# Norm sums moved a group on, range 2 moved ahead, diagonal attention steps joined, and a residual update by transfers, in a two-layer decoder trunk on eight cores

## The chip, the cores and the metric

The kernel runs on one Trainium2 chip, the same program on all 8 cores, each with its own sequence of 2048 tokens (batch 8). No core talks to another. The metric is the device time in microseconds of the slowest core, as the median of several executions. A core has TensorE (matrix products), VectorE and ScalarE (elementwise work), GpSimd (called POOL: elementwise work and DMA issues) and SyncE (DMA issues). TensorE's clock has two levels, 1.2 and 2.4 GHz; the profile gives the granted share of the higher one.

## The reference, cut to what matters

```python
# layer 0: retention (chunkwise), then a ConvFFN; layer 1: differential attention on shared K/V, then a ConvFFN
x = x + rms_norm(retention(rms_norm(x, g0), w_in, w_out), g1)
x = x + rms_norm(conv_ffn(rms_norm(x, g5), w_up0, conv0, w_down0), g7)
k, v = split(rms_norm(x, g2) @ w_kv)                       # 8 heads, 2 maps of 64 each
q = rms_norm(x, g3) @ w_q
a = softmax(q1 @ k1.T, causal) - lam * softmax(q2 @ k2.T, causal)
x = x + rms_norm(rms_norm(a @ v, g_sub) * (1 - lam0) @ w_out, g4)
x = x + rms_norm(conv_ffn(rms_norm(x, g6), w_up1, conv1, w_down1), g8)

def conv_ffn(xn, w_up, conv_w, conv_b, w_down):            # D 1024, F 2816
    h = causal_depthwise_conv3(xn @ w_up) + conv_b         # 2F wide
    g, u = split(h)
    return (silu(g) * u) @ w_down
```

The output is x, float32; matmuls take bf16 and add up in float32.

## The kernel before, in words

The residual stream x (1024 features by 2048 tokens, float32) stays in SBUF for the whole run, in four token ranges `xr[0..3]` of 512 tokens, each of 8 feature chunks of 128 partitions. Each engine has its own instruction stream, written out by hand in the order below; semaphores (`ev`, a planned count per event) order the streams against each other. An engine works strictly in its order, so an instruction that waits holds up all behind it. The stages are A (retention), W (its output projection), F0 (ConvFFN of layer 0), B (K, V and Q projections), At (attention), C (output projection of range 3), F1 (ConvFFN of layer 1).

**W** (class `Post`): for each range r, 8 groups `dc` of 16 matmuls (L728) into PSUM. ScalarE empties each group (L759) and squares it (L762); TensorE sums the squares over features with a matmul by ones (`pe_stat`, L748). At the end of a range ScalarE makes the scale, VectorE multiplies, and POOL and VectorE add the residual. In ranges 2 and 3 the pre-norm of F0 for ranges 0 and 1 is made beside it: ScalarE squares two chunks of x after each of the groups 0 to 3 (L1072), and TensorE sums them right after the same group (L974).

**F0, F1** (class `Ffn`): two halves `hf` of 1024 tokens. In a half, 22 steps `fc`: 32 matmuls with an up weight block `wu` (L1026; 512 KB in HBM, cast to bf16 by POOL's DMA into one of 4 buffers), the convolution on ScalarE and VectorE, and the product `mT` on POOL (L956). `load_first` issues the first three blocks ahead of the stage; block `fc + 3` is issued at step `fc` of POOL's stream, ahead of the product of that step. At the start of F0 POOL first adds the last range's residual (L796), at the start of F1 likewise (L1967). Then the down projection (L1038): 16 groups (dc, rr) of 22 matmuls, dc a feature chunk and rr one of the half's two ranges, with 8 weight blocks `wd` in 2 buffers; block dc is issued when group (dc - 2, 1) is done. The order is `self.groups` (rr inside dc), but in F1's second half the last four groups are (6, 0), (7, 0), (6, 1), (7, 1). ScalarE empties each group into `hb[rr]` (L1131) and squares it; TensorE sums the squares. When a range's 8 chunks are done, `act_post` makes the scale (L1158, L1160), VectorE multiplies (`dve_post`, L1177) and the residual is added, on VectorE where c % 3 == 2 (L1180), else on POOL (`pool_add`, L936). In F1's second half range 2's scale is made after group 14, and VectorE and POOL do range 2, then range 3. SyncE stores the results (`out_sp`, L2039): ranges 1 and 0 whole, ranges 2 and 3 in three pieces each.

**At**: units (r, h) of a query range and one of 8 heads, in order. A unit has 4r + 4 steps `kb`, one for each block of 128 keys. In a step TensorE makes two score matrices (L1742; a diagonal block first gets a mask matmul, L1739, and is narrower by 128 columns for each block that lies ahead of it), ScalarE takes the exponential (L1834), and TensorE adds probabilities times values (L1754). TensorE's stream for step s is: scores of s + 2, a filler if step s has one, values of s. Fillers (`fillers()`) are placed by step number: "q" and "c" (8 matmuls of a projection of the next or the last range, L1781), "t" (transposition of a finished unit's output, L1796), "cs" and "n" (a norm's sum). All use PSUM bank 7, so each waits until the one before is copied out (for "t" and "q" L1934 and L1937, for "c" L1945, on VectorE from range 1 on). VectorE's epilogue of a unit has three parts, at its second, third and fourth diagonal step (L1876 to L1897), then squares; the next unit's first values wait for it. In VectorE's stream the epilogue part of a step stands ahead of the copy of that step's filler. POOL makes the unit's inner norm (`unit`), and the sums of squares of the post-norms (`presum`). After "cs" VectorE normalizes the last range's projection, a chunk at each of 8 steps (`POST`, L1918).

## Time and profile before

| | us |
|---|---|
| three runs | 2293.66, 2299.86, 2550.24 |
| median of the runs | 2299.86 |
| the profiled execution | 2294.36 |
| its span, slowest core (core 3) | 2292.7 |
| spans of the 8 cores | 2279.2 to 2292.7 |
| TensorE busy | 2074.2 (90%) |
| VectorE, ScalarE, POOL busy | 1165.0, 1117.3, 812.5 |

All profile rows are of core 3. A busy share is an average over stages; what a change in a stage is worth is read from what ends the waits there. A matmul's end is modelled, and matmuls overlap, so starts are the better marks.

### The profile page before, as it was taken

The page shows a single profiled execution, that of the slowest core. Times are in us where ns is not written, and L with a number is a line of the kernel's source. Part 1 is how long each engine was busy: PE and PEld are TensorE (multiplying, and loading weights), DVE is VectorE, ACT ScalarE, POOL GpSimd, SP SyncE. Part 2 cuts the span into 40 slices and gives each one's busy share as a digit, 9 for nine tenths or more (in the row PEclk, how much of TensorE's full clock was granted, in tenths as well). Part 3 has the DMA queues.
Part 4 walks back from the last instruction along what each step waited for, and adds up shares of the span by engine and source line. Part 5 has one row for each costly group of instructions (what it writes and reads, how often), then busy time and mean ns, then how long its engine had stood idle before and what let it go on. Part 6 is the DMA issues. An engine that isn't in the chain of part 4 may idle for free.

```text
span 2292.7 us, 36112 instructions; the slowest of 8 cores (2279.2 to 2292.7 us)
## 1 busy us (share of the span) xinstructions
PE 2074.2 (90%) x11533; PEld 988.3 (43%) x11533; DVE 1165.0 (51%) x1897; ACT 1117.3 (49%) x1717; POOL 812.5 (35%) x824
## 2 busy tenths in 40 slices
PE   4789999999888999999999988798988999999994
PEld 1334444444333444444444444455554344434442
DVE  2455545442157751797144354645362776159813
ACT  3546656663344543444432364466776445334421
POOL 3334444432124330453130144353573443034313
PEclk7899999999999999999999998899999999999997
DMA  9113031221114453244523322122121344435533
GB/s 285 46 28 47 10 47 20 47 65 42 60 37 75 81 92 67 40 80 73 103 44 46 47 41 44 29 38 39 25 38 28 65 74 88 78 75 102 93 57 99
DMA packets 61988, 142.84 MB, mean 62 GB/s; under 512 B 3952, under 2 KB 18544, under 8 KB 61808
## 3 DMA queue, kind: packets, MB, share of 16 engines
q0 software_dynamic: 43584, 106.05, 28.0%
q1 hardware_dynamic: 18224, 34.47, 4.5%
q8 instruction: 102, 1.67, 0.3%
q14 instruction: 78, 0.64, 0.1%
HBM read 238.16 MB, written 8.39 MB: 108 GB/s over the span
## 4 chain that ended last, share of the span: by engine, by line
PE 75%; DVE 8%; issue 6%; ACT 4%; POOL 3%; DMA 3%; SPq 1%; DVEq 0%; POOLq 0%; ACTq 0%
PE psum L1026 21%; PE psum L1038 13%; PE psum L1754 5%; PE psum L728 5%; PE psum L437 4%; PE psum L411 4%; PE psum L424 4%; PE psum L1781 4%; PE psum L1534 3%; PE psum L1742 3%; PE psum L1523 2%; PE psum L974 1%; DVE hbf L1177 1%; DMA wu<-w_up 1%; PE psum L502 1%
## 5 line engine op out<-in xcount | busy, mean ns | idle before, releaser
L1026 PE MATMUL psum<-xnh,wu 128*128 128x512 bf16 x2816 | 616.9, 382 | 17.7 <-DMA wu<-w_up 15.9
L1026 PEld LDWEIGHTS psum<-xnh,wu 128*128 128x128 bf16 x2816 | 276.4, 98 | 357.1 <-issue 31.9
L1834 ACT ACTIVATE pT<-psum 128x1024 bf16<-128x1024 f32 (+1 forms) x320 | 271.0, 897 | 144.0 <-PE psum L1742 140.5
L1038 PE MATMUL psum<-mT,wd 128*128 128x512 bf16 x1408 | 316.9, 382 | 3.4 <-DMA wd<-w_down 3.4
L956 POOL TENSOR_TENSOR mT<-sgf,acc 128x1024 bf16<-128x1024 bf16 x88 | 192.9, 2192 | 326.7 <-DVE acc L1217 326.7
L1214 DVE SCALAR_TENSOR_TENSOR acc<-psum,small,acc 128x1023 f32<-128x1023 f32 x176 | 225.6, 1282 | 78.1 <-ACT acc L1115 68.8
L1115 ACT ACTIVATE acc<-psum,small 128x1022 f32<-128x1022 f32 (+1 forms) x176 | 210.2, 1202 | 102.8 <-PE psum L1026 76.5
L1217 DVE SCALAR_TENSOR_TENSOR acc<-psum,small,acc 128x1022 f32<-128x1022 f32 x176 | 225.6, 1282 | 18.4
L1038 PEld LDWEIGHTS psum<-mT,wd 128*128 128x128 bf16 x1408 | 138.3, 98 | 171.9 <-issue 10.0
L1754 PE MATMUL psum<-vaug,pT 128*128 128x129 bf16 x2176 | 192.8, 229 | 19.4 <-DVE of L1860 11.2
L1754 PEld LDWEIGHTS psum<-vaug,pT 128*128 128x128 bf16 x2176 | 137.8, 101 | 86.8 <-issue 71.6
L1131 ACT ACTIVATE hbf<-psum,small 128x512 f32<-128x512 f32 x64 | 44.0, 687 | 232.1 <-PE psum L1038 232.1
L411 PE MATMUL psum<-xn,wqk 128*128 128x512 bf16 x512 | 127.1, 389 | 18.4 <-DVE xn L622 9.0
L1120 ACT ACTIVATE sgf<-acc 128x1024 bf16<-128x1024 f32 x88 | 92.4, 1050 | 84.0 <-DVE acc L1217 82.4
L1177 DVE TENSOR_TENSOR hbf<-hbf,rstd_p 128x512 f32<-128x512 f32 x64 | 56.0, 911 | 151.5 <-ACT rstd_p L1160 151.5
L679 DVE SCALAR_TENSOR_TENSOR Sf<-Sf,psum 128x512 f32<-128x512 f32 x112 | 71.9, 684 | 120.1 <-PE psum L502 120.1
L437 PE MATMUL psum<-wvg,xn 128*128 128x512 bf16 x512 | 122.6, 383 | 7.0 <-ACT wvg L572 7.0
L424 PE MATMUL psum<-wvg,xn 128*128 128x512 bf16 x512 | 125.9, 391 | 3.0 <-POOL wvg L324 3.0
L1742 PE MATMUL psum<-qo,kTb 64*128 64x512 bf16 (+3 forms) x640 | 119.2, 368 | 8.3 <-ACT pT L1834 8.0
L728 PE MATMUL psum<-yT,wout 128*128 128x512 bf16 x512 | 121.0, 392 | 0.0
L1168 DVE SCALAR_TENSOR_TENSOR xnh<-x,small,rstd_f 128x512 bf16<-128x512 f32 x64 | 48.6, 827 | 117.5 <-ACT rstd_f L1090 117.5
L936 POOL TENSOR_TENSOR x<-hbf,x 128x512 f32<-128x512 f32 x48 | 70.8, 1488 | 95.9 <-DVE hbf L1177 95.9
(195 smaller groups left out, 2687.8 us busy)
## 6 DMA issues: line engine op xcount, KB each, us to landing
wu<-w_up POOLq DMA_DIRECT2D x88, 512.0 KB, 5.4
wd<-w_down POOLq DMA_DIRECT2D x32, 704.0 KB, 6.4
x<-xT SPq DMA_DIRECT2D x4, 2048.0 KB, 17.7
xs<-xT SPq DMA_DIRECT2D x4, 2048.0 KB, 8.7
ring<-b_w_q_blocks POOLq DMA_DIRECT2D x32, 256.0 KB, 3.9
ring<-b_w_out_blocks POOLq DMA_DIRECT2D x27, 256.0 KB, 3.8
wvg<-a_w_in POOLq DMA_DIRECT2D x6, 1024.0 KB, 11.9
ring<-w_k_blocks POOLq DMA_DIRECT2D x16, 256.0 KB, 4.4
```

Source lines behind the costliest of these rows:

```text
L411: m = pe.matmul(PS(qk_bank(u, j)), lhsT=wqk[0 if j < 2 else 1][:, kc, j % 2 * 128:(j % 2 + 1) * 128], rhs=xn_r[r][:, kc, :], start=(kc == ...
L424: m = pe.matmul(PS(0), lhsT=xn_r[g // 4][:, kc, g % 4 * 128:(g % 4 + 1) * 128], rhs=wvg[h % 2][0][:, kc, :], start=(kc == 0), stop=(kc == 7))
L437: m = pe.matmul(PS(1), lhsT=xn_r[g // 4][:, kc, g % 4 * 128:(g % 4 + 1) * 128], rhs=wvg[h % 2][1][:, kc, :], start=(kc == 0), stop=(kc == 7))
L728: m = pe.matmul(PS(self.bank(r, dc)), lhsT=lhsT(k, dc), rhs=rhs(k), start=(k == 0), stop=(k == self.nk - 1))
L956: pool.tensor_tensor(out=self.mT[:, fc, :], in0=self.sgf[fc % 2], in1=self.acc[fc % 2][1], op=ALU.mult).then_inc(*self.m.inc((hf, fc)))
L1026: m = pe.matmul(PS(bb + rr), lhsT=self.wu[ws][:, kc, j * 128:(j + 1) * 128], rhs=self.xnv(rr)[:, kc, :], start=(kc == 0), stop=(kc == 7))
L1038: m = pe.matmul(PS(self.dbank(i)), lhsT=self.wd[dc % 2][:, k, :], rhs=self.mT[:, k, rr * 512:(rr + 1) * 512], start=(k == 0), stop=(k == 21))
L1115: act.activation(out=self.acc[s][j][:, o:1024], in_=psum[:, bb * 512 + o:bb * 512 + 1024], func=AF.Identity, bias=self.cw(3, fcj), scale=s ...
L1214: dve.scalar_tensor_tensor(out=acc[:, 1:1024], in0=h[:, 0:1023], scalar=self.cw(1, fcj), in1=acc[:, 1:1024], op0=ALU.mult, op1=ALU.add).th ...
L1217: dve.scalar_tensor_tensor(out=acc[:, 2:1024], in0=h[:, 0:1022], scalar=self.cw(0, fcj), in1=acc[:, 2:1024], op0=ALU.mult, op1=ALU.add).th ...
L1754: mm = pe.matmul(ACC(i), lhsT=pT[s % 3][:, m, j * 128:(j + 1) * 128], rhs=vaug[kb // 4][:, kb % 4, h, :], start=(kb == 0 and i in (0, 3, 6 ...
L1834: act.activation(out=pT[s % 3][:, :, w:512], in_=psum[:, s % 2 * 1024:s % 2 * 1024 + 1024].rearrange("p (a b) -> p a b", a=2)[:, :, w:512] ...
```

## The change

In **W**, TensorE's sums for F0's pre-norm move from groups 0 to 3 to groups 1 to 4, each over the squares made after the group before.

In **F0 and F1**, `load_first` issues four up weight blocks instead of three, and POOL's first step issues none. In F1's second half the group order becomes dc 0 to 3 with both ranges, then (4 to 7, 0), then (4 to 7, 1); range 2's scale is made after group 12. Since all four late weights are then in use at once, blocks 6 and 7 get buffers of their own (`wdl`, in the space of the up weights, free by then), and POOL issues the blocks in the order 2, 3, 6, 7, 4, 5.

In **At**, the last two diagonal blocks of a unit become one step: 4r + 3 steps in a unit, 288 instead of 320 in all. The last block's scores stand beside the block before it in PSUM, one exponential covers both, and the two later parts of the epilogue follow each other. All fillers get new places.

At the **end**, SyncE stores `xr[3]` into the output as soon as stage C has finished it, early in F1. In F1 range 3 is no longer added on VectorE and POOL: VectorE multiplies, and POOL issues three DMAs that add `hb[1]` to what the output holds. Range 2 is stored in two pieces.

```diff
-                if r >= 2 and dc < 4:
-                    for c in (2 * dc, 2 * dc + 1):
+                if r >= 2 and 1 <= dc <= 4:
+                    for c in (2 * dc - 2, 2 * dc - 1):
...
-            self.order = [self.groups, self.groups if prev is None else self.groups[:12] + [(6, 0), (7, 0), (6, 1), (7, 1)]]
+            self.order = [self.groups, self.groups if prev is None else self.groups[:8] + [(dc, rr) for rr in range(2) for dc in range(4, 8)]]
...
+        def by_dve(self, r, c):
+            return c % 3 == 2 or (self.first and r == 3)
...
         def load_wd(self, pool, hf, dc):
+            if (hf, dc) in self.late:
+                pool.dma_start(out=self.wdl[dc - 6].rearrange("p a b -> p (a b)"), in_=w_down_r[self.l][dc]).then_inc(*self.wd_late[dc - 6].inc("late"))
+                return
...
-            for fc in range(3):
+            for fc in range(4):
                 self.load_wu(pool, 0, fc)
...
-                    if fc + 3 < 22:
+                    if fc + 3 < 22 and (hf, fc) != (0, 0):
                         self.load_wu(pool, hf, fc + 3)
...
-                for dc in range(2, 8):
+                if self.first and hf == 1:
+                    pool.wait_ge(self.up.sem, self.up[1, 21, 1])
+                for dc in (2, 3, 6, 7, 4, 5) if self.first and hf == 1 else range(2, 8):
                     self.load_wd(pool, hf, dc)
...
-                    if self.first and (hf, i) == (1, 14):
+                    if self.first and (hf, i) == (1, 12):
                         self.act_post(act, 1, 0)
...
+                self.dve_prs(dve, 3)
+                for c in range(8):
+                    dve.wait_ge(self.hb_c.sem, self.hb_c[1, c, 1])
+                    dve.tensor_tensor(out=self.hb[1][:, c, :], in0=self.hb[1][:, c, :], in1=self.rstd_p[1], op=ALU.mult).then_inc(*self.pn.inc((3, c)))
...
-    STEPS = [(r, h, kb) for r in RNG for h in range(8) for kb in range(4 * r + 4)]
+    STEPS = [(r, h, kb) for r in RNG for h in range(8) for kb in range(4 * r + 3)]
...
-            put(4 * h + 9, ("t", 0, h))
-        for c, p in enumerate((7, 10, 14, 16, 19, 23, 26, 30)):
+            put(3 * h + 7, ("t", 0, h))
+        for c, p in enumerate((6, 8, 9, 11, 12, 14, 17, 20)):
             put(p, ("q", c, 1))
...
-                put(S0[r] + n * (h + 1) + 6, ("t", r, h))
+                put(S0[r] + n * (h + 1) + (5 if r == 1 else 6), ("t", r, h))
...
-        places = {1: (7, 8, 12, 16, 20, 24, 28, 32, 36, 40, 44, 47, 50, 53, 56, 59, 61),
-                  2: (9, 12, 19, 24, 31, 36, 43, 48, 55, 60, 67, 72, 76, 80, 84, 87, 91)}
+        places = {1: (6, 7, 9, 11, 14, 16, 18, 21, 24, 28, 31, 35, 38, 42, 45, 49, 52),
+                  2: (9, 11, 16, 22, 27, 33, 38, 44, 49, 55, 60, 66, 70, 74, 77, 80, 84)}
...
+            parts = [(kb, w, w)] + ([(kb + 1, 128, 384)] if kb == 4 * r + 2 else [])
...
+            if kb == 4 * r + 2:
+                for m in range(2):
+                    mm = pe.matmul(ACC(6 + m), lhsT=pT[s % 3][:, m, 128:256], rhs=vaug[r][:, 3, h, :], start=False, stop=True, skip_group_check=True)
...
-            w = width(s)
+            w = width(s) if kb < 4 * r + 2 else 128
...
-            if j == 3:
-                dve.wait_ge(t_pv.sem, t_pv[s])
+            if j == 2:
                 dve.reciprocal(out=rcp[:, 6:8].rearrange("p (a b) -> p a b", b=1), in_=PS(6, 258, 0).rearrange("p (a b) -> p a b", b=129)[:, :, 128:129]).then_inc(*t_e.inc((u, "r2")))
...
+        sp.wait_ge(c3_xd.sem, c3_xd.total)
+        sp.wait_ge(c3_xp.sem, c3_xp.total)
+        sp.dma_start(out=outT_v[:, :, 1536:2048], in_=xr[3]).then_inc(*e_res.inc("out"))
...
+    def out_pool(pool):
+        pool.wait_ge(e_res.sem, e_res["out"])
+        for n, (c0, c1) in enumerate(ADDS):
+            pool.wait_ge(F1.pn.sem, F1.pn[3, c1 - 1])
+            pool.dma_start(out=outT_v[:, c0:c1, 1536:2048], in_=F1.hb[1][:, c0:c1, :], accum_op=ALU.add).then_inc(*e_add[n].inc("add"))
```

(`ADDS` is chunks 0 to 2, 3 to 5, 6 and 7. In range 3 of attention the "c" fillers move from steps 9, 16, 24, 32, 40, 48, 56, 64 to 9, 15, 24, 30, 38, 45, 53, 60 of the range.)

## Rows read from the trace of the kernel before

**Rows 1.** The page, part 4: the chain that ended last, by engine

```profile
PE 75%; DVE 8%; issue 6%; ACT 4%; POOL 3%; DMA 3%; SPq 1%; DVEq 0%; POOLq 0%; ACTq 0%
```

**Rows 2.** Busy time by stretch: us; per engine busy (count); clock, DMA share, GB/s

```profile
521.60:672.40 150.80, 129.92 (x565) 56.24 (x564) 43.36 (x47) 53.64 (x92) 30.78 (x23) 0.96 0.18 53
1301.00:1351.40 50.40, 41.53 (x365) 23.81 (x366) 27.37 (x106) 37.30 (x102) 19.09 (x29) 0.95 0.27 43
1351.40:1470.60 119.20, 97.11 (x777) 53.15 (x775) 63.08 (x210) 55.93 (x75) 55.22 (x63) 0.88 0.25 36
2264.00:2292.70 28.70, 0.59 (x3) 0.10 (x1) 20.16 (x18) 2.49 (x4) 17.73 (x12) 0.57 0.39 146
```

**Rows 3.** TensorE's waits, 560 to 700 us: total, times, longest

```profile
PE psum L974 <- ACT sqf L1072: 16.0, 8, 2.7
```

**Rows 4.** Timeline of TensorE, 575 to 645 us: start, length, line, [idle <-releaser]

```profile
591.66 5.30 PE L728 MATMUL psum<-yT,wout 128*128 128x512 bf16 x16
599.69 3.61 PE L728 MATMUL psum<-yT,wout 128*128 128x512 bf16 x16
```

**Rows 5.** Timelines of POOL and TensorE, 655 to 735 us

```profile
693.02 0.57 POOL L924 DMA_DIRECT2D wu<-w_up  x1
693.61 2.16 POOL L956 TENSOR_TENSOR mT<-sgf,acc 128x1024 bf16<-128x1024 bf16 x1
699.90 35.47 PE L1026 MATMUL psum<-xnh,wu 128*128 128x512 bf16 x153 [6.49 <-DMA wu<-w_up]
```

**Rows 6.** TensorE's waits, 1790 to 1810 us, and POOL's timeline there

```profile
PE psum L1026 <- DMA wu<-w_up: 5.3, 1, 5.3
...
1794.23 0.57 POOL L924 DMA_DIRECT2D wu<-w_up  x1
```

**Rows 7.** DMA issues, 2042 to 2048 and 2056 to 2060: KB, us to landing

```profile
outT<-x SPq DMA_DIRECT2D x1, 2048.0 KB, 7.6
wu<-w_up POOLq DMA_DIRECT2D x1, 512.0 KB, 10.0
...
wu<-w_up POOLq DMA_DIRECT2D x1, 512.0 KB, 5.1
```

**Rows 8.** TensorE's waits in attention, 1301 to 1752 us

```profile
PE psum L1796 <- DVE qo L1937: 12.1, 3, 5.4
PE psum L1754 <- DVE of L1860: 11.2, 15, 1.0
PE psum L1781 <- DVE qo L1934: 9.6, 6, 2.1
PE psum L1742 <- ACT pT L1834: 8.0, 20, 0.5
```

**Rows 9.** Timeline of TensorE at a unit's end in range 1

```profile
1383.31 3.11 PE L1781 MATMUL psum<-qo,ring 128*128 128x512 bf16 x8 [1.61 <-DVE qo L1934]
```

**Rows 10.** Timeline of VectorE: first and last of an epilogue's 14 operations

```profile
1657.98 0.18 DVE L1876 RECIPROCAL rcp<-psum 128x3 f32<-128x3 f32 x1 [5.39 <-PE psum L1754]
...
1661.42 0.35 DVE L1860 SCALAR_TENSOR_TENSOR of<-psum,rlm,of 128x128 f32<-128x128 f32 x1
```

**Rows 11.** Timeline of TensorE in the last down projection

```profile
2249.17 4.91 PE L1038 MATMUL psum<-mT,wd 128*128 128x512 bf16 x22 [1.78 <-DMA wd<-w_down]
```

**Rows 12.** Timelines of ScalarE, VectorE and SyncE, 2264 to 2290 us

```profile
2266.73 0.63 ACT L1160 ACTIVATE rstd_p<-rstd_p 128x512 f32<-128x512 f32 x1
2283.30 1.28 DVE L1177 TENSOR_TENSOR hbf<-hbf,rstd_p 128x512 f32<-128x512 f32 x2
2266.55 20.81 SPq L2039 DMA_DIRECT2D outT<-x  x6
```

**Rows 13.** DMA issues of the whole span: KB each, median us to landing

```profile
wd<-w_down POOLq DMA_DIRECT2D x32, 704.0 KB, 6.4
outT<-x SPq DMA_DIRECT2D x4, 768.0 KB, 3.5
outT<-x SPq DMA_DIRECT2D x2, 512.0 KB, 2.8
```

More of the change, by code:

```diff
@@ L846, in __init__ @@
             self.groups = [(dc, rr) for dc in range(8) for rr in range(2)]
[L847 removed]
+            self.order = [self.groups, self.groups if prev is None else self.groups[:8] + [(dc, rr) for rr in range(2) for dc in range(4, 8)]]
             hdr = [(hf, dc, rr) for hf in range(2) for dc, rr in self.order[hf]]
             wu_keys = [[(hf, fc) for hf, fc in hfc if fc % 4 == i] for i in range(4)]
[L850 removed]
+            self.late = [(1, 6), (1, 7)] if prev else []
+            wd_keys = [[(hf, dc) for hf in range(2) for dc in range(8) if dc % 2 == i and (hf, dc) not in self.late] for i in range(2)]
             self.wu_in = [ev_on(prev.wu_in[i], k) if prev else dma_ev(n + f"wu{i}_in", k) for i, k in enumerate(wu_keys)]
@@ L853, in __init__ @@
             self.first = prev is not None
+            self.wd_late = [ev_on(e_wo[i], ["late"]) for i in range(len(self.late))]
             self.sqk = [] if self.first else [(r, c) for r in (0, 1) for c in range(8)]
@@ L1053, in pe @@
                     dc, rr = self.order[hf][i]
-                    if rr == 0:
+                    if rr == 0 and (hf, dc) in self.late:
+                        pe.wait_ge(self.wd_late[dc - 6].sem, self.wd_late[dc - 6]["late"])
+                    elif rr == 0:
                         pe.wait_ge(self.wd_in[dc % 2].sem, self.wd_in[dc % 2][hf, dc])
@@ L1275, in ffn_memory @@
             wd=[buf(f"wd{l}{i}", wd + i * 5632, [22, 128], BF16) for i in range(2)],
+            wdl=[buf(f"wdl{l}{i}", wu + i * 5632, [22, 128], BF16) for i in range(2)],
             acc=[[buf(f"acc{l}{s}{j}", AC + (s * 2 + j) * 4 * KB, [1024], F32) for j in range(2)] for s in range(2)],
@@ L1736, in scores @@
             diag = kb >= 4 * r
+            parts = [(kb, w, w)] + ([(kb + 1, 128, 384)] if kb == 4 * r + 2 else [])
             if diag:
+                for n, (b, c, q) in enumerate(parts):
+                    for m in range(2):
+                        pe.matmul(PS(s % 2 * 2 + m)[:, c:c + 128], lhsT=ident_bf, rhs=maskneg, start=(n == 0), stop=False, skip_group_check=True)
+            for b, c, q in parts:
                 for m in range(2):
-                    pe.matmul(PS(s % 2 * 2 + m)[:, w:w + 128], lhsT=ident_bf, rhs=maskneg, start=True, stop=False, skip_group_check=True)
-            for m in range(2):
-                half = slice(m * 64, m * 64 + 64)
-                mm = pe.matmul(PS(s % 2 * 2 + m)[:, w:512], lhsT=kTb[half, h, kb * 128:(kb + 1) * 128], rhs=QO[r % 2][half, h, w:512],
-                               start=not diag, stop=True, skip_group_check=diag)
+                    half = slice(m * 64, m * 64 + 64)
+                    mm = pe.matmul(PS(s % 2 * 2 + m)[:, c:c + 512 - q], lhsT=kTb[half, h, b * 128:(b + 1) * 128], rhs=QO[r % 2][half, h, q:512],
+                                   start=not diag, stop=True, skip_group_check=diag)
             mm.then_inc(*t_st.inc(s))
@@ L1755, in values @@
                                start=(kb == 0 and i in (0, 3, 6)), stop=(kb == 4 * r + j), skip_group_check=True)
+            if kb == 4 * r + 2:
+                for m in range(2):
+                    mm = pe.matmul(ACC(6 + m), lhsT=pT[s % 3][:, m, 128:256], rhs=vaug[r][:, 3, h, :], start=False, stop=True, skip_group_check=True)
             mm.then_inc(*t_pv.inc(s))
@@ L2041, in out_sp @@
             sp.wait_ge(e.sem, e["out"])
+    def out_pool(pool):
[3 more added lines that the diff above has]
+            pool.dma_start(out=outT_v[:, c0:c1, 1536:2048], in_=F1.hb[1][:, c0:c1, :], accum_op=ALU.add).then_inc(*e_add[n].inc("add"))
+        for e in e_add:
+            pool.wait_ge(e.sem, e["add"])
     with st:
```

42 lines of the change are left out of this document (23 added, 19 removed).

## The prediction

> **What bounds the kernel now.** I read the page's chain of work first: TensorE holds 75% of the chain that ends last [rows 1], so a microsecond counts where TensorE waits or runs slowly, and in the stretch behind its last matmul. The table by stretches says where that is [rows 2]: the output projection of layer 0 (busy 129.9 of 150.8 us, granted clock 0.96), attention range 1 (TensorE busy 97.1 of 119.2 us, clock 0.88, the lowest), and the last 28.7 us, in which TensorE does 0.59 us of work. TensorE's waits name the causes: 16.0 us in eight waits for norm squares (L974 on L1072) [rows 3], 6.49 us in one wait for an up weight [rows 5]. The timeline shows that such a wait costs twice: the sixteen matmuls of L728 behind one take 5.30 us, where 3.61 us is usual [rows 4], because the granted clock falls to the lower of its two levels (1.2 of 2.4 GHz). The waits in attention are small and many, nearly all on VectorE [rows 8].
>
> **The change part by part.**
>
> *Norm sums a group on.* In ranges 2 and 3 of the projection TensorE sums the squares of the ConvFFN's pre-norm one group later. It waits today because ScalarE makes them only after it has emptied the same group; a group later it has had 3.61 us more, and the longest wait is 2.7 us [rows 3, 4]. The eight waits go: 16.0. With them go the slow groups: 5.30 - 3.61 = 1.7 us in the one shown; there are three (1.7, 1.7 and 1.1), 4 us together. ScalarE issues nothing new, and its six square buffers hold the two pairs that are now in flight. -20; bounds -16 (the waits alone) and -21.
>
> *A fourth up weight ahead, layer 0.* Up weight 3 is queued on POOL behind the residual adds, so it is issued at 693.02, and TensorE waits 6.49 us for it, until 699.90 [rows 5]. Issued ahead, it is there. Late next is weight 4: POOL does the product of step 0 (2.16 us) in the freed place, 693.0 to 695.2, and issues it then. It lands 5.1 us later if undisturbed [rows 7], or 6.9 at most, as the one of 693.02: at 700.3 to 702.1. TensorE, which starts the stage at 672.4, where the stretch of [rows 2] ends, and makes 32 matmuls of 0.217 us a step [rows 4], wants it at 700.2. So 0 to 1.9 us of wait remain, and the slow clock behind the wait (153 matmuls in 35.47 us, 2.3 over 0.217 each [rows 5]) mostly goes. -8; bounds -5 and -9.
>
> *The same in layer 1, with the early store of range 3.* The wait there is 5.3 us, for a load issued at 1794.23 [rows 6]. But SyncE now starts a 2 MB store as soon as POOL's last add of this range is done, at that same time, and weight 4 follows 2.2 us later. The trace has this pair: a load issued 2 us behind a 2 MB store landed in 10.0 us instead of 5.1 [rows 7]. So weight 4 lands at about 1806.4 where TensorE could use it at 1801.4, and a wait of 5 us stands one step later than the old one. 0; bounds -5 (the store hidden) and +2. The Trainium skill speaks against this part, too (DMA: Bandwidth & Descriptors, section "Issuing engines are not separate DMA queues": transfers of all issuing engines run on the same 16 DMA engines and interleave); by that rule the part brings 0, without it -5, and the 10.0 us agree.
>
> *Joined diagonal steps and the moved filler steps.* TensorE's instructions stay the same in number: four mask matmuls, four scores and six values stand in one step instead of two. ScalarE saves one short exponential in each of 32 units, off the path. The 20 waits for exponentials (8.0 us [rows 8]) shrink, I reckon by half. Against that, VectorE's epilogue is a chain of 3.8 us (1657.98 to 1661.77 [rows 10]) that starts behind the step before the joined one, and the next unit's values wait for its end: it is not shortened, and the step ahead, with two masks and two scores more, comes some 0.3 us later. Over 32 units I book this at 0; bounds -6 and +8.
> What the places do: in range 1 a unit's transposition stood at the third diagonal step, its copy out queued behind two thirds of the epilogue, and the next projection filler waited 1.61 us for that copy and then ran at the lower clock (3.11 us for eight matmuls, 0.39 each, against 0.23 in L728's 3.61) [rows 4, 9]. There are six such waits, 9.6 us [rows 8]. Now it stands at the second, behind one third (1.3 of the 3.8 us), and the way to the filler is one short step shorter, so some 0.65 us each is left: -6. The copy now delays the rest of the epilogue, some 0.45 us at each of six boundaries: +3. The clock of 0.88 costs range 1 14 us [rows 2]; the lows follow these waits, and I give half back: -7. Of the 12.1 us in three waits of a transposition for the filler before it [rows 8], the one of 2.0 us goes (two steps lie between now); the others come from VectorE's post-norm work, which moves along: -2. With -1 for eight steps fewer in range 0 I take -13. Bounds: -28 (all of range 1's clock, half of the waits) and +6 (nothing from the clock, the epilogue on the path).
>
> *Range 2 four groups in front.* The groups are the same 16. The wait of 1.78 us for a down weight [rows 11] is kept: the weight that takes over last has one group (4.91 us) between its buffer's release and its use, and needs about 6.4 us [rows 13]. Weights 3, 6 and 7 are now issued together, some 15 us of transfer with about 20 us until weight 4 behind them is wanted. 0; +5 if weight 4 is late. What it buys is VectorE: it works 20.2 us of the tail [rows 2], range 2's part first; now that part runs beside the last four groups, and range 3's starts when its scale is ready, at 2267.4 [rows 12].
>
> *The last range by accumulating transfers.* Today 25.3 us lie between that scale and the end of the span. After the change: eight multiplications with POOL idle, 0.68 each as in the pair at 2283.30, 5.5 us; three accumulating transfers, issued by POOL (0.6 us each) after the third, sixth and eighth; the last landing; and 2.9 us from there to the end, as today (last store issued at 2287.0, landed 2.8 us later [rows 12, 13]). No accumulate runs in the trace. Cheapest, the last one lands like the plain 512 KB store: 5.5 + 0.6 + 2.8 + 2.9 = 11.8, a gain of 13. Near it in kind is the casting load, which POOL issues too and which works on the data: 704 KB in 6.4 us and 512 KB in 5.1 [rows 7, 13], so 192 KB in 1.3 us, 150 GB/s, and 1.6 us ahead; the 2 MB take 14 us: 2.6 (three multiplications and the issue) + 1.6 + 14 + 2.9 = 21, a gain of 4. Dearest, half of that rate: 35, a loss of 10. I take -7, between cheapest and nearest.
> The Trainium skill (Collectives: The Full Stack, "Why ReduceScatter is half of AllGather") says that an adding transfer reads two sources and so reaches half a copy's rate; as an estimate with that page, half of the plain stores' 375 GB/s (768 KB in 3.5 us, 512 KB in 2.8) gives a tail of 18 us, a gain of 7, against 13 by the plain row, and no run here shows it yet.
>
> **Sum.** -20 - 8 + 0 - 13 + 0 - 7 = -48 on the profiled execution's 2294.36 us (span 2292.7): 2246 us, a ratio of 0.979. That execution lies 0.2% under the median of the runs shown, 2299.86.
>
> **The rivals.**
> *Attention gives nothing.* The epilogue chain is as long as before, and if the clock stays at 0.88 in range 1, the -13 becomes 0 to +6: 2259 to 2265. For it: the 3.8 us chain [rows 10]. Against it: the waits that the new places shorten [rows 8, 9].
> *The accumulating transfers are slow.* Tail +10 instead of -7: 2263; at half that rate again 28 us more, 2291. For it: no row shows one. Against it: plain stores land 768 KB in 3.5 us [rows 13].
> *Attention gives more*: -28, which gives 2231; with the store of layer 1 hidden, 2226.
> *Slower than before.* If at every unit end of ranges 1 to 3 TensorE waits for the two joined epilogue parts (1.6 us more) and then drops to the lower clock as at 1383.31 (1.2 us for the filler, some 0.5 for the values [rows 9]), a unit costs 3.3 us more, 24 units 79: -35 + 79 gives 2338. From 11 such units on the change brings nothing; from 25 (range 0 among them) it is slower by over 2%. Against it: the epilogue makes TensorE wait at unit ends already (15 waits on L1860, 11.2 us), and range 0, which has many of them, keeps 0.95 [rows 2, 8].
> *It does not do what it says*: weight 4 of layer 0 could be as late as weight 3 was; then -8 is -1, 2253.
>
> **How the numbers follow.** Forecast 0.60 (2235 to 2257 by its own bounds), attention gives nothing 0.15, slow transfers 0.12, attention gives more 0.08, slower 0.03, weight 4 late 0.02. Range 2225 to 2268: it takes in the rivals at 2253 to 2265 and the fast one; outside lie transfers still slower, the slower case and the far ends, under 0.2. A measurement of this kernel tells about 2% from no change, 46 us: 2249 against the profiled execution, 2254 against the median. Three quarters of the forecast lie below, 0.45, with the fast rival and 0.01 of the late weight 0.54. Within 2%: 0.43. Slower by over 2%: 0.03.
>
> **What would show it.** Right: no wait of L974 on L1072 in the projection, and no group of sixteen over 4 us in its ranges 2 and 3; a wait of at most 1.9 us for an up weight in layer 0, one of about 5 us in layer 1, a step later; waits on L1934's successor in range 1 under 1 us each, and a granted clock there of 0.93 or more; the last scale to the end in 16 to 20 us, the accumulating transfers landing in 3 to 9 us. Wrong: the projection gaining under 16; range 1 still at 0.88, or ranges 0 and 1 over 165 us (170 now); a transfer of over 15 us; a wait for down weight 4.

## The result, and the profile after

| | before | after |
|---|---|---|
| median of the runs compared | 2297.65 us | 2260.12 us |
| profiled execution, its span | 2294.36 us, 2292.7 | 2260.09 us, 2258.6 |
| ratio, 95% interval | | 0.9841, 0.9818 to 0.9863 |

In some executions, and in all of the first eight experiments below, one die ran at a lower granted clock: the medians and ratios leave such executions out, and those eight experiments are read on the other die, cores 4 to 7.

The change gains 38 us, 1.6%, on the medians and 34 us on the profiled execution, where 48 us were forecast for it: inside the range, within 2%, not in the class to which I gave the larger chance. By stages (from the first instruction of one to the first of the next, median of the eight cores, in the two profiled executions) the gain and the forecast stand like this:

| stage | before | after | difference | forecast |
|---|---|---|---|---|
| output projection, layer 0 | 150.8 | 127.0 | -23.7 | -20 |
| ConvFFN 0, first five steps | 42.7 | 35.7 | -7.0 | -8 |
| attention range 0 | 48.9 | 60.0 | +11.1 | -1 |
| attention range 1 | 119.3 | 107.4 | -12.0 | -10 |
| attention ranges 2 and 3 | 130.5, 151.5 | 131.3, 150.0 | -0.7 | -2 |
| ConvFFN 1, first five steps | 42.8 | 42.6 | -0.2 | 0 |
| last matmul to the end | 28.7 | 26.5 | -2.2 | -7 |

The other stages differ by 1 us or less each. So two terms hold the miss: range 0 of attention is 12 us behind its forecast and the tail 5; the projection, 4 better than forecast, hides a part of it.

The page's chain that ended last, after (before: [rows 1]):

```profile
PE 72%; DVE 10%; issue 6%; DMA 4%; ACT 3%; POOL 2%; SPq 1%; DVEq 0%; ACTq 0%; POOLq 0%
```

VectorE has two points more of it, TensorE three less. The table by stretches, with the columns of [rows 2]: output projection, ranges 0 and 1, start of ConvFFN 1, tail:

```profile
523.00:649.60 126.60, 122.75 (x564) 55.26 (x563) 43.31 (x46) 53.71 (x93) 31.40 (x24) 0.99 0.27 67
...
1270.20:1328.80 58.60, 43.82 (x361) 23.67 (x360) 25.84 (x102) 36.69 (x94) 17.92 (x27) 0.90 0.23 37
1328.80:1436.80 108.00, 88.82 (x777) 50.99 (x775) 65.02 (x210) 55.23 (x67) 56.86 (x64) 0.93 0.24 40
...
1737.50:1782.10 44.60, 38.03 (x162) 16.24 (x161) 31.00 (x28) 18.64 (x27) 19.77 (x14) 0.89 0.50 103
2232.80:2258.60 25.80, 0.58 (x2) 0.10 (x1) 4.91 (x8) 2.49 (x4) 4.50 (x4) 0.56 0.60 122
```

The projection is nearly all matmul (122.75 of 126.60 us, clock 0.99 instead of 0.96). Range 1's clock rose from 0.88 to 0.93; range 0's fell from 0.95 to 0.90, and TensorE is idle in it for 14.8 us instead of 8.9.

TensorE's waits over the whole of attention, after (total, times, longest; before: [rows 8]). L1774 are the values (L1754 before), L1884 the sums of VectorE's epilogue (L1860), L1917 its last reciprocal, L1804 the projection fillers (L1781), L1957 the copy of a transposition (L1934), L1858 the exponentials (L1834):

```profile
PE psum L1774 <- DVE of L1884: 18.0, 28, 1.1
PE psum L1774 <- DVE rcp L1917: 13.3, 12, 1.6
PE psum L1804 <- DVE qo L1957: 9.1, 6, 4.6
...
PE psum L1762 <- ACT pT L1858: 2.1, 4, 1.0
```

The waits for exponentials went from 8.0 to 2.1 us. Those of the values for the epilogue grew: 18.0 us in 28 waits instead of 11.2 in 15, and 13.3 in 12 for the last reciprocal, where before it were 5.7 in 8. What the join saved at one end of the step (5.9 us), it paid more than twice at the other (14.4 us).

In range 1 alone, the waits of the fillers for the copy of a transposition (first row), and of a transposition for the copy of the filler ahead of it (second row), before and then after:

```profile
PE psum L1781 <- DVE qo L1934: 9.6, 6, 2.1
PE psum L1796 <- DVE qo L1937: 5.4, 1, 5.4
```

```profile
PE psum L1804 <- DVE qo L1957: 9.1, 6, 4.6
PE psum L1819 <- DVE qo L1960: 1.0, 1, 1.0
```

Two rows of TensorE's timeline show the starts of the two ConvFFNs, with the wait for up weight 4 in brackets (before: [rows 5, 6]):

```profile
678.95 11.38 PE L1036 MATMUL psum<-xnh,wu 128*128 128x512 bf16 x52 [1.14 <-DMA wu<-w_up]
```

```profile
1772.27 13.04 PE L1036 MATMUL psum<-xnh,wu 128*128 128x512 bf16 x46 [6.28 <-DMA wu<-w_up]
```

In the tail, the accumulating transfers (KB, median us from issue to landing), and what POOL does last (the groups of the kernel's last line; ns, and when it begins):

```profile
outT<-hbf POOLq DMA_DIRECT2D x2, 768.0 KB, 8.3
outT<-hbf POOLq DMA_DIRECT2D x1, 512.0 KB, 10.7
```

```profile
L2081 POOLq DRAIN  x1: 5790/5790/5790, 2252.5 to 2252.5; - x1
```

The last transfer lands at 2252.5; POOL, which waited for it, then drains for 5.8 us, and the span ends at 2258.6. In the kernel before, the drain stands behind POOL's last two additions:

```profile
2284.12 2.79 POOL L936 TENSOR_TENSOR x<-hbf,x 128x512 f32<-128x512 f32 x2 [1.30 <-DVE hbf L1177]
L2043 POOLq DRAIN  x1: 7786/7786/7786, 2284.7 to 2284.7; - x1
```

It ends at 2292.5, 5.6 us behind the end of the last addition at 2286.9.

### The profile page after: what moved, and what is told of

Its sections match the earlier page's. It is cut to its first block, busy times and chain, and to the rows that moved or that the text cites. A ratio compares the mean times of both kernels' runs of the same rounds, so it can differ in the third digit from the quotient of the medians.

```text
span 2258.6 us, 35902 instructions; the slowest of 8 cores (2248.8 to 2258.6 us)
## 1 busy us (share of the span) xinstructions
PE 2059.6 (91%) x11533; PEld 984.2 (44%) x11533; DVE 1155.9 (51%) x1895; ACT 1113.6 (49%) x1685; POOL 806.3 (36%) x821
## 4 chain that ended last, share of the span: by engine, by line
PE 72%; DVE 10%; issue 6%; DMA 4%; ACT 3%; POOL 2%; SPq 1%; DVEq 0%; ACTq 0%; POOLq 0%
PE psum L1036 19%; PE psum L1049 13%; PE psum L1774 5%; PE psum L728 5%; PE psum L437 5%; PE psum L411 4%; PE psum L424 4%; PE psum L1551 3%; PE psum L1762 3%; PE psum L1804 3%; PE psum L1540 2%; DMA wu<-w_up 2%; DVE of L1884 2%; DVE of L1881 1%; DVE acc L1227 1%
## 5 line engine op out<-in xcount | busy, mean ns | idle before, releaser
L1858 ACT ACTIVATE pT<-psum 128x1024 bf16<-128x1024 f32 (+1 forms) x288 | 267.3, 978 | 134.2 <-PE psum L1762 131.4
L1049 PE MATMUL psum<-mT,wd 128*128 128x512 bf16 x1320 | 296.5, 381 | 3.7 <-DMA wd<-w_down 3.7
L1774 PE MATMUL psum<-vaug,pT 128*128 128x129 bf16 x2112 | 186.1, 230 | 32.7 <-DVE of L1884 18.0
L1049 PEld LDWEIGHTS psum<-mT,wd 128*128 128x128 bf16 x1320 | 129.6, 98 | 161.6 <-issue 9.4
L1774 PEld LDWEIGHTS psum<-vaug,pT 128*128 128x128 bf16 x2112 | 134.3, 102 | 99.3 <-issue 88.3
L1190 DVE TENSOR_TENSOR hbf<-hbf,rstd_p 128x512 f32<-128x512 f32 x56 | 46.8, 868 | 141.6 <-ACT rstd_p L1173 141.6
L1762 PE MATMUL psum<-qo,kTb 64*128 64x512 bf16 (+3 forms) x640 | 114.0, 369 | 3.7 <-ACT pT L1858 2.1
L944 POOL TENSOR_TENSOR x<-hbf,x 128x512 f32<-128x512 f32 x42 | 61.1, 1465 | 103.2 <-DVE hbf L1190 103.2
```

Source lines behind the costliest of these rows:

```text
L1049: m = pe.matmul(PS(self.dbank(i)), lhsT=w[:, k, :], rhs=self.mT[:, k, rr * 512:(rr + 1) * 512], start=(k == 0), stop=(k == 21))
L1774: mm = pe.matmul(ACC(i), lhsT=pT[s % 3][:, m, j * 128:(j + 1) * 128], rhs=vaug[kb // 4][:, kb % 4, h, :], start=(kb == 0 and i in (0, 3, 6 ...
L1858: act.activation(out=pT[s % 3][:, :, w:512], in_=psum[:, s % 2 * 1024:s % 2 * 1024 + 1024].rearrange("p (a b) -> p a b", a=2)[:, :, w:512] ...
```

## The experiments

All the experiments start from the changed kernel unless said otherwise. The numbers of the first eight are the median span of cores 4 to 7 in the profiled execution (the changed kernel has 2254.4 us there, the kernel before 2287.3), and stage times as medians of these four. The diffs are cut to what matters: `...` stands for hunks left out, and where a line names operations only ("reciprocal r1", "as in r0_split"), it is short for code.

**Range 0 without the join (r0_split)**

```diff
-    STEPS = [(r, h, kb) for r in RNG for h in range(8) for kb in range(4 * r + 3)]
+    STEPS = [(r, h, kb) for r in RNG for h in range(8) for kb in range(4 * r + 4 - (r > 0))]
...
-            put(3 * h + 7, ("t", 0, h))
+            put(4 * h + 9, ("t", 0, h))
...
-            if j == 2:
+            if j == (2 if r > 0 else 3):
                 dve.reciprocal(out=rcp[:, 6:8]...
...
```

> The changed kernel, but attention range 0 keeps four steps a unit, with the filler places it had before; ranges 1 to 3 stay joined. In the changed kernel range 0 takes 60.0 us (median of the cores), before it took 48.9. Theory 1 (the join closes a loop in range 0: the values of the joined step free the accumulators only behind VectorE's whole later epilogue, 2.6 us, and ScalarE's squares of the unit wait for that epilogue ahead of the next unit's exponentials): range 0 returns to 49 us, the other stages keep their times, and the time falls by 11 us, a ratio near 0.979. Theory 2 (the 11 us are a shift between ranges, work of range 0's end that range 1 now finds done): range 1 grows from 107.4 to about 118 us and the time stays within 3 us of the changed kernel's, 0.984.

Range 0 took 48.3 us instead of 59.3 on these cores, range 1 107.4 instead of 107.9, and the span was 2242.4, 12 us less. Theory 1: the join in range 0, with the filler places that go with it, costs 11 us, and nothing of it is a shift into range 1. On three of the four cores range 0 has its clock back, too (0.98 to 0.99, one shown here); on core 4 it is 0.89, and range 0 takes 52.3 us:

```profile
1262.10:1310.40 48.30, 39.48 (x361) 22.76 (x360) 26.57 (x104) 36.96 (x101) 18.91 (x28) 0.98 0.29 45
```

**ScalarE's squares a step later (r0_squares)**

```diff
-                if r == 0 and kb == 2:
-                    squares((r, h))
+            if s >= 3 and STEPS[s - 3][0] == 0 and STEPS[s - 3][2] == 2:
+                squares(STEPS[s - 3][:2])
```

> The changed kernel, joined in all ranges; alone ScalarE's four squares of a unit of range 0 stand one step later, behind the exponential of the next unit's joined step instead of ahead of it. Theory 1a (it is ScalarE's order that closes the loop: squares wait for the epilogue, and the next exponential waits behind the squares): the unit of 8.4 us falls to 6 to 7 us, range 0 from 60.0 to 49 to 53 us, and the time by 7 to 11 us. Theory 1b (it is the length of VectorE's epilogue behind the joined step alone, 2.6 us for which the accumulators are held): range 0 stays at 58 us or more, the time within 2 us.

Range 0 stayed at 59.0 us and the span at 2254.1: theory 1a falls. TensorE's waits in range 0 on one core:

```profile
PE psum L1804 <- ACT qo L1828: 6.0, 5, 1.5
PE psum L1774 <- DVE rcp L1917: 4.3, 4, 1.3
PE psum L1774 <- DVE of L1884: 3.1, 4, 0.8
```

The values wait for VectorE's epilogue as before (4.3 and 3.4 us in the changed kernel), and the fillers wait longer for copies on ScalarE, which the squares now delay. The squares were queued behind the epilogue; their place did not hold the unit.

**The epilogue in a shorter order (epi_short)**

```diff
-                reciprocal r1; wait("r1"); scale("c1"); factor l1 (3:6); wait("l1"); join("c0"); join("b1")
-                reciprocal r2; wait("r2"); scale("d0"); factor l2 (7:8); wait("l2"); join("b2")
+                reciprocal r1; reciprocal r2; wait("r1"); scale("c1"); wait("r2"); scale("d0")
+                factor l1 (3:8); wait("l1"); join("c0"); join("b1"); join("b2")
```

> The changed kernel, joined in all ranges, squares where they were; alone VectorE's epilogue behind the joined step is put in another order: both reciprocals first, then both scalings, one factor for all five columns instead of two, then the three sums (8 instructions and 2 turns on the path instead of 9 and 4). Theory 1b (TensorE's values of the next unit wait for the accumulators until this chain of 2.6 us is over): the chain falls to about 2.0 us, each of the 8 units of range 0 gains 0.5 us, so range 0 falls from 60.0 to 54 to 57 us, and the ranges behind it by 0 to 3 us each. Rival (the unit is held by something else, such as the order of the filler steps on ScalarE and TensorE): range 0 stays within 1.5 us of 60.

In ranges 1 to 3 VectorE's squares behind the chain also get one wait more, which the diff leaves out.

Range 0 fell from 59.3 to 52.2 us, as expected by theory 1b and a little more. What I had not expected is the rest: range 1 fell from 107.9 to 101.4, range 2 from 131.6 to 123.4, range 3 from 150.0 to 141.2, and the span from 2254.4 to 2223.2. VectorE's chain behind one joined step of range 0, in the changed kernel and in this one (start, length, the instructions in order):

```profile
1288.30 0.18 DVE L1909 RECIPROCAL rcp<-psum 128x3 f32<-128x3 f32 x1 [1.61 <-PE psum L1778]
...
1289.18 0.61 DVE L1884 SCALAR_TENSOR_TENSOR of<-psum,rlm,of 128x128 f32<-128x128 f32 x2
1289.70 0.16 DVE L1917 RECIPROCAL rcp<-psum 128x2 f32<-128x2 f32 x1
...
1290.55 0.35 DVE L1884 SCALAR_TENSOR_TENSOR of<-psum,rlm,of 128x128 f32<-128x128 f32 x1
```

```profile
1282.94 0.18 DVE L1908 RECIPROCAL rcp<-psum 128x3 f32<-128x3 f32 x1 [1.65 <-PE psum L1777]
1283.04 0.14 DVE L1909 RECIPROCAL rcp<-psum 128x2 f32<-128x2 f32 x1
1283.23 0.61 DVE L1880 TENSOR_SCALAR of<-psum,rcp 128x128 f32<-128x128 f32 x2
...
1284.08 0.87 DVE L1883 SCALAR_TENSOR_TENSOR of<-psum,rlm,of 128x128 f32<-128x128 f32 x3
```

2.60 us there (1288.30 to 1290.90), 2.01 here (1282.94 to 1284.95), close to the medians in every range (2.60 to 2.66, and 2.01). 32 units by 0.6 us are 19 us; attention gained 30. The table by stretches of one core shows what came with it (ranges 0 to 3; the changed kernel has clocks of 0.90, 0.93, 0.95 and 0.94):

```profile
1266.00:1317.30 51.30, 38.76 (x366) 22.46 (x365) 23.54 (x95) 35.52 (x93) 17.73 (x27) 1.00 0.25 42
1317.30:1418.70 101.40, 85.17 (x773) 48.87 (x771) 61.60 (x202) 54.82 (x69) 57.37 (x64) 0.95 0.26 43
1418.70:1542.10 123.40, 113.26 (x1099) 66.45 (x1095) 61.39 (x211) 82.92 (x91) 53.27 (x61) 0.99 0.22 36
1542.10:1683.30 141.20, 129.58 (x1355) 79.04 (x1352) 61.06 (x204) 114.91 (x127) 88.65 (x88) 0.98 0.17 28
```

TensorE is idle for 50.5 us of the four ranges, where it was 65.0 in the changed kernel (one core of each), and its busy time is 366.8 us instead of 383.2 for the same matmuls: half of the gain is time not waited, half is the higher clock.

So at 2.60 us the chain behind the joined step costs time in all four ranges, not in range 0 alone.

**Range 1's transposition one step later (r1_place)**

```diff
-                put(S0[r] + n * (h + 1) + (5 if r == 1 else 6), ("t", r, h))
+                put(S0[r] + n * (h + 1) + 6, ("t", r, h))
```

> The changed kernel, but in range 1 a unit's transposition stands one step later, at the joined step of the next unit (step 6 of 7) instead of the one ahead of it, as it does in ranges 2 and 3. In the changed kernel range 1 takes 107.4 us; before, 119.3. Theory P (the gain of range 1 comes from the place: the copy of the transposition must not stand behind the later epilogue): the copy now waits behind the whole 2.6 us epilogue, the filler behind it waits again, and range 1 goes back up to 114 to 120 us. Theory J (the gain comes from the join, fewer steps and exponentials): range 1 stays at 107 to 109 us.

Range 1 took 131.2 us, 23 more, and 12 more than before the change; the span 2274.9. Theory P, and beyond its bound: TensorE's six waits of a filler for this copy in range 1 total 28.3 us (9.1 in all of attention in the changed kernel), and the clock is 0.85:

```profile
PE psum L1804 <- DVE qo L1957: 28.3, 6, 7.2
```

The new place is what the join needs; with the old one the joined range 1 is slower than the unjoined one.

**The early store later (store_late)**

```diff
         sp.wait_ge(c3_xp.sem, c3_xp.total)
+        sp.wait_ge(F1.up.sem, F1.up[0, 8, 1])
         sp.dma_start(out=outT_v[:, :, 1536:2048], in_=xr[3]).then_inc(*e_res.inc("out"))
```

> The changed kernel, but the early 2 MB store of range 3 waits until TensorE has finished the up products of step 8 of layer 1's ConvFFN. In the changed kernel the store is issued at 1758.6 and up weight 4 at 1760.6; the weight lands 11.4 us later, and TensorE waits 6.3 us for it. Theory 1 (the store and the weight share the transfer engines): alone, the weight lands 5 to 7 us after its issue, the wait falls to 0 to 2 us, and the first five steps of this layer from 42.6 to about 37 us; the time falls by 4 to 6 us. Theory 2 (weight 4 is late because of POOL's queue, and would land late without the store): the wait stays over 4 us and the time within 1.5 us.

The first five steps of layer 1 took 35.4 us instead of 42.9, the span was 2247.8 (-7): theory 1. The loads of this stretch land 5.7 us after their issue (median of three; in the changed kernel 10.4, the median of four), and no wait for an up weight is left:

```profile
wu<-w_up POOLq DMA_DIRECT2D x3, 512.0 KB, 5.7
```

```profile
wu<-w_up POOLq DMA_DIRECT2D x4, 512.0 KB, 10.4
```

**Who waits for the last transfers (tail_spwait)**

```diff
-        for e in e_add:
-            pool.wait_ge(e.sem, e["add"])
+        for e in e_add:
+            sp.wait_ge(e.sem, e["add"])
```

> The changed kernel, but SyncE instead of POOL waits for the three accumulating transfers to land; POOL ends when it has issued them. In the changed kernel the last one lands at 2252.5 and the span ends at 2258.6: behind its last wait POOL shows a closing drain of 5.8 us. Theory 1 (that drain takes 5.6 to 5.8 us from POOL's last instruction, whatever that is; before, it was 5.6 us from the last addition): POOL's drain ends about 5.8 us after the last issue, at 2249, beside the transfers; the span ends 0.2 to 0.5 us after the last landing, 5 to 6 us earlier. Theory 2 (the drain belongs to the transfers that POOL has issued and follows their landing): it ends 5.8 us after the landing as now, and the time stays within 1 us.

Neither theory. The tail fell by 2.1 us, from 26.7 to 24.5. On one core the last transfer landed at 2250.7, and POOL's drain ended at 2253.6:

```profile
L2081 POOLq DRAIN  x1: 14767/14767/14767, 2238.8 to 2238.8; - x1
```

So the drain shows two bounds: 5.6 to 5.8 us behind POOL's last instruction (in the kernel before 5.6 us behind its last addition, in the changed kernel 5.8 behind its last wait), and 2.9 us behind the landing of transfers that POOL has issued (2.9 on all four cores here, and again in best1).

**Plain stores in place of accumulating ones (tail_plain)**

```diff
-            pool.dma_start(out=outT_v[:, c0:c1, 1536:2048], in_=F1.hb[1][:, c0:c1, :], accum_op=ALU.add)...
+            pool.dma_start(out=outT_v[:, c0:c1, 1536:2048], in_=F1.hb[1][:, c0:c1, :])...
```

> The changed kernel, but its three last transfers on POOL's queue store without adding (the residual of the last range is left out of the result). In the changed kernel 2 MB land within 13.7 us from the first issue, the last one 10.7 us after its own. Theory 1 (adding costs the transfer engines a second read, about twice the time): the three land within about 8 us of the first issue, the last about 5 us after its own, and the end comes 5 to 6 us earlier. Theory 2 (the time is that of a transfer issued by POOL, whether it adds or not): the landing times stay within 1 us.

Theory 1: the tail fell by 6.6 us. The same 2 MB in the changed kernel's tail and here (queue: packets, MB, share of 16 engines in windows of 22 and 16 us):

```profile
q0 software_dynamic: 1072, 2.10, 56.1%
```

```profile
q0 software_dynamic: 560, 2.10, 35.1%
outT<-hbf POOLq DMA_DIRECT2D x2, 768.0 KB, 4.5
outT<-hbf POOLq DMA_DIRECT2D x1, 512.0 KB, 4.7
```

Adding doubles the packets (that the second half are reads of the output is not shown). From the first issue to the last landing it is 13.7 us with and 7.6 us without adding, and an issue holds POOL for 1.31 to 1.37 us instead of 0.72 to 0.81.

**Five corrections together (best1)**

```diff
+ range 0 as in r0_split, the store as in store_late, the waits as in tail_spwait, the epilogue as in epi_short
-    ADDS = [(0, 3), (3, 6), (6, 8)]
+    ADDS = [(0, 2), (2, 4)]     # chunks 4 to 7: multiplied and added on VectorE, stored plainly by SyncE
```

> The changed kernel with five corrections: range 0 in four steps a unit, the early store behind step 8 of the up products, SyncE waiting for the accumulating transfers, the epilogue of joined steps in the shorter order, and the last range's chunks divided: 0 to 3 by multiplication and two accumulating transfers of 512 KB, 4 to 7 by multiplication and addition on VectorE and two plain stores of 512 KB. Theory: the terms add: -11 (range 0), -7 (the wait in layer 1), the tail from 26.5 to 16 to 19 us (-8 to -10), the epilogue -2: about 2232 us, 0.971 of the kernel before. Rival (the terms eat each other, or the accumulating and the plain stores slow each other so that the tail stays over 22 us): 2238 us or more.

The span was 2209.3, 45 us under the changed kernel's 2254.4. The terms expected added up to 28 to 30; the epilogue, booked at 2 because epi_short's result was still unknown, gave some 20 in ranges 1 to 3 (102.5, 124.5 and 142.3 us). The tail was 18.7 us, as expected; its plain stores took 6.0 and 7.2 us beside the accumulating transfers, where alone they take 2.8 [rows 13].

**No accumulating transfer (best2), and the same with range 0 joined (best3)**

```diff
+                    for k in (c - 1, c) if c % 2 else ():
+                        dve.wait_ge(self.pn.sem, self.pn[3, k])
+                        dve.tensor_tensor(out=xr[3][:, k, :], in0=self.hb[1][:, k, :], in1=xr[3][:, k, :], op=ALU.add)...
-    def out_pool(pool): ...     # nor the early store; four stores of 512 KB by SyncE
+                reciprocal r1; reciprocal r2; wait("r2"); factor l1 (3:8); scale("c1"); scale("d0")
+                wait("c1"); join("c0"); join("b1"); wait("d0"); join("b2")
```

> The changed kernel without accumulating transfers and without the early store: VectorE multiplies and adds the last range two chunks at a time, and SyncE stores each pair (512 KB) plainly. Range 0 in four steps a unit; the epilogue of every range ordered so that the factor is made first and no instruction waits for the one just ahead of it, apart from the factor for the reciprocal. Theory T1 (plain stores keep up with VectorE, and POOL's drain is over long before): 16 instructions of 0.605 us from the last scale, 9.7, one store of 2.8, then 0.3: 13 us from the last scale to the end, against 22.4 in the changed kernel and 15.1 in best1. Rival T2 (the accumulating way is as good, because stores of 512 KB behind each other slow each other): 15 us or more. Theory on the chain: 2.0 us becomes 1.8, the ranges 1 to 3 gain 1 to 3 us each against best1. Sum: best1 less 2 in the tail and less 2 to 8 in attention, about 2204 us on an undisturbed die, 0.963 of the kernel before.

> As best2, but range 0 keeps the joined steps (three a unit). Theory 1b (what the join costs in range 0 is the chain behind the joined step, and shrinks with it): with a chain of 1.8 us range 0 takes 50 to 51 us, against 52.2 at 2.0 us, 60 at 2.6 us and 48.5 unjoined, and the whole is within 3 us of best2. Rival (a fixed cost of the join in range 0, such as its filler places): range 0 stays at 52 us or more and the whole is 3 to 5 us over best2.

From here on the times are medians as in the result, with the ratio to the kernel before; stage times are medians of all eight cores. best2: 2212.6 us, 0.9642 of the kernel before (0.9629 to 0.9655). best3: 2215.4 us, 0.9648 (0.9635 to 0.9661). T1 holds to the tenth: 13.0 us from the last scale to the end, tail 16.4. VectorE's sixteen instructions, pairs at 1.21 us, set it, and a store lands 0.4 to 0.5 us after the next is issued:

```profile
2194.93 1.29 DVE L1270 TENSOR_TENSOR hbf<-hbf,rstd_p 128x512 f32<-128x512 f32 x2 [5.27 <-ACT rstd_p L1173]
2196.14 1.28 DVE L1273 TENSOR_TENSOR x<-hbf,x 128x512 f32<-128x512 f32 x2
```

```profile
outT<-x SPq DMA_DIRECT2D x4, 512.0 KB, 2.8
```

The chain fell to 1.85 us, but ranges 1 to 3 gained only 0.1, 0.7 and 0.7 us against best1, less than I expected, and against epi_short, where with 2.01 us they took 101.4, 123.4 and 141.2, nothing. So below 2.0 us the chain no longer sets the time of these ranges; what does stays open. In best3 range 0 took 50.7 us: with chains of 2.6, 2.0 and 1.86 us the joined range 0 takes 60.0, 52.2 and 50.7, against 48.1 unjoined in best2. Theory 1b holds, but for 2.6 us: so much the joined range 0 still takes more, by the rest of the chain or by its filler places.

**Two parts alone on the kernel before (before_sums_weight)**

```diff
-                if r >= 2 and dc < 4:
-                    for c in (2 * dc, 2 * dc + 1):
+                if r >= 2 and 1 <= dc <= 4:
+                    for c in (2 * dc - 2, 2 * dc - 1):
-            for fc in range(3):
+            for fc in range(4):
                 self.load_wu(pool, 0, fc)
...
```

> The kernel before with two parts of the change alone: the norm sums of the projection one group on, and a fourth up weight ahead in both layers; no early store, attention and tail as before. Theory: the projection falls from 150.8 to 127 us and the first five steps of layer 0 from 42.7 to 35.7, as in the changed kernel; in layer 1 nothing collides with weight 4, and the first five steps fall from 42.8 to about 36 us: -24, -7 and -7, 2256 us, a ratio near 0.983, as good as the whole change. Rival (weight 4 of layer 1 is late by itself): that stage stays at 40 us or more, and the sum is -31.

2259.5 us, 0.9837 (0.9822 to 0.9852): these two small edits alone give what the whole change gives. By stage: projection 126.7, start of layer 0 35.5, start of layer 1 36.5 (the rival falls). All the rest of the change, -12 in range 1 and -2 in the tail against +11 in range 0 and +6 in layer 1's start, comes to nothing.

**best2 without any join (best2_unjoined)**

```diff
-    STEPS = [(r, h, kb) for r in RNG for h in range(8) for kb in range(4 * r + 4 - (r > 0))]
+    STEPS = [(r, h, kb) for r in RNG for h in range(8) for kb in range(4 * r + 4)]
+ (the filler places of the kernel before, and the epilogue in two parts in every range)
```

> As best2, but no range joined: four diagonal steps a unit and the filler places of the kernel before in all ranges; the epilogue keeps best2's order within its parts (here two parts again behind the last two steps, together 2.4 us). Theory J (the join is worth something because it lets the two late parts be one chain of 1.85 us: one factor for five columns, no turn in between): ranges 2 and 3 go from 124 and 142 back towards the 130 and 151 of the kernel before, to 127 to 130 and 146 to 150, and range 1, with its old place too, to 112 to 119: in all 20 to 28 us over best2, about 2237, a ratio near 0.975. Theory O (the order without waits for the instruction just ahead is what gained, the join nothing): ranges 2 and 3 stay at 123 to 126 and 140 to 144, range 1 at 102 to 112, and the time within 10 us of best2.

2241.2 us, 0.9765 (0.9749 to 0.9782), 29 us over best2: theory J. Ranges 1 to 3 took 117.5, 130.2 and 148.5 us, against 102.4, 123.8 and 141.6. In range 1 the clock is as low as before the change (one core):

```profile
1319.80:1437.60 117.80, 94.92 (x767) 52.34 (x777) 63.56 (x210) 56.01 (x76) 55.93 (x64) 0.88 0.24 37
```

So the join is worth having in ranges 1 to 3, once the two late parts of the epilogue are made one short chain; joined as the change had it, it kept both parts with all their turns. The filler places go back here, too, and an unjoined kernel with range 1's transposition a step earlier was not run: how much of range 1's 15 us is the join and how much the place stays open.

## Why the prediction was right and wrong

*Norm sums, -20:* right in mechanism, too small by 3.7 and outside its own bounds (-16 and -21). No wait on ScalarE's L1085 is left in ranges 2 and 3, no group of sixteen there takes over 3.62 us. What was sized too small is the clock: TensorE's busy time fell by 7.2 us (129.92 to 122.75), where 4 were counted for three slow groups; the sums themselves had run at the lower clock, too (0.89 to 1.10 us a pair before, 0.59 after).

*Fourth up weight, layer 0, -8:* right, -7.0; the wait for weight 4 is 1.14 us, within the 0 to 1.9 worked out.

*Layer 1, 0:* right, -0.2; the wait stands one step later and is 6.3 us instead of about 5. That the store is its cause is shown by store_late. The Trainium skill's rule (DMA: Bandwidth & Descriptors, "Issuing engines are not separate DMA queues") agrees with the measured 11.4 us of that load beside the store and 5.2 without.

*Attention, -13:* wrong, it gave -1.6. The step that failed is the sentence on the join, "Over 32 units I book this at 0; bounds -6 and +8". I saw that the chain is not shortened and that the values wait for its end, and then priced only the 0.3 us by which it starts later. But unjoined, the first part of the late epilogue ran beside TensorE's last diagonal step; joined, all 2.6 us stand behind the last values of the unit. In range 2 the values' waits for the epilogue grew, too, from 1.8 to 9.0 us on the profiled core, and what the shorter waits for exponentials and transpositions saved came out even with it. In range 0, with three steps in all, there was nothing to save: its eight units take 7.5 us on the mean instead of 6.1 (60.0 and 48.9 in all), +11, beyond the upper bound. r0_split shows that it is the join with its filler places, r0_squares that it is not the place of ScalarE's squares, epi_short and best3, which keep the filler places, that all but 2.6 us of it goes with the chain's length. Ranges 0 and 1 together take 167.4 us, over the 165 that were named as a sign of being wrong. Range 1's part came out near its forecast: -12.0 against -10. TensorE's idle time there fell from 22.1 to 19.2 us (forecast -6 and +3) and its busy time from 97.1 to 88.8 with the clock's rise (forecast -7). Its waits did so only in part as I had it: the six waits of a filler still add up to 9.1 us instead of 9.6, because one of 4.6 came in, while the transposition's own wait fell from 5.4 to 1.0. The other five, 1.6 us before with fillers of 3.1 us and more behind them [rows 9], are 1.0 us or less now, and the fillers behind them take 1.89:

```profile
1362.67 1.89 PE L1804 MATMUL psum<-qo,ring 128*128 128x512 bf16 x8 [1.00 <-DVE qo L1957]
```

*Range 2 four groups in front, 0:* right; the wait of 1.8 us for a down weight is still there, and weight 4 is not late.

*Accumulating transfers, -7:* the direction was right, the size wrong: -2.2, and from the last scale to the end 22.4 us on the profiled core (23.1 in the median of the eight) where 16 to 20 were to show it (the three land in 7.3, 9.3 and 10.7 us). Three terms were off. The issue holds POOL for 1.3 us, not 0.6. For the 2 MB I had 14 us at the casting load's rate and took a value a third of the way from there to the plain store; 13.7 were measured, so the nearest row was the price and the step towards the cheapest was hope. And "2.9 us from there to the end, as today" misread [rows 12]: those 2.9 us were not the store's, they were the rest of POOL's drain behind its last addition. With POOL waiting for the transfers the drain starts anew behind them: 6.1 us. The Trainium skill (Collectives: The Full Stack, "Why ReduceScatter is half of AllGather") has the adding step of ReduceScatter, which reads two sources, at half a copy's rate; 13.7 against 7.6 us in tail_plain come near it, 1.8 times.

*The rivals.* The time is that of "attention gives nothing" (2259 to 2265), but not by its mechanism, so that the number meets it is chance: it supposed that range 1 kept its low clock, while range 1 gained more than was forecast and range 0 lost it. The slower rival was the right mechanism in range 0's eight units: a price of 1.4 us a unit there, against the 3.3 I gave it; in the 24 others its waits came, too, as in range 2, but their time did not grow by over 1 us in any range.

## What to carry to other kernels

When two steps are joined, look for what ran beside the second one: the follow-up work of the first now stands in one piece behind both, and where a unit is short nothing covers it. A chain that is waited for at each unit's end is worth shortening before anything else is moved: independent instructions first, one factor for all columns, no instruction that waits for the one just ahead of it; here 0.6 us in each of 32 units gave 30 us, and the next 0.15 us next to nothing outside range 0. And a change of many parts is best priced stage by stage, and each part alone: two of them gave everything, and the others cancelled.

## What was not expected of the hardware

POOL's closing drain ends 5.6 to 5.8 us behind its last instruction, or 2.9 us behind the landing of the last transfer that it issued, whichever is later in these runs, so it pays to have POOL done early: in best2 POOL's drain starts at 2189.8 and takes 7.8 us, and the span ends 0.3 us after the last store lands. An accumulating transfer has about twice the packets of a plain one (1072 against 560 for 2 MB), 13.7 against 7.6 us, and 1.3 against 0.75 us of issue. And with a chain shorter by 0.6 us the granted clock of the four ranges was 0.92 to 1.00 on cores 4 to 7, where the changed kernel has 0.83 to 0.96; that was half of what it gained.
